# Retention output product: two passes over the heads merged into one, each head's accumulation group closed at once

**Profiler page.** The page is one execution under the profiler, slowest core; times in us unless marked ns, Lnnn a source line. Parts: engine busy times, 40 slices in busy tenths (PEclk is TensorE's granted clock), DMA queues, the critical chain, the costliest instruction groups (busy, mean ns, idle before and its releaser), DMA issues.

```text
span 3912.5 us, 44173 instructions
## 1 busy us (share of the span) xinstructions
PE 3652.3 (93%) x17330; PEld 2970.5 (76%) x17330; DVE 2179.1 (56%) x2115; ACT 901.7 (23%) x1003; POOL 1152.7 (29%) x505
## 2 busy tenths in 40 slices
PE   7878999998899999999999999998999799989997
PEld 5667778887787887777788888875688688877875
DVE  7698451275753664545321221354379988866646
ACT  3344221121122332212110000122322122234221
POOL 0000533343243222233343443441122121124432
PEclk9999999999899999999999999998999899999998
DMA  3234313352135665642111111123333455473421
GB/s 129 71 76 121 102 49 108 102 162 69 33 119 132 163 163 136 166 121 92 43 48 44 47 48 49 56 79 104 129 114 131 138 162 156 146 224 126 145 86 59
DMA packets 538866, 415.58 MB, mean 106 GB/s; under 512 B 33352, under 2 KB 496584, under 8 KB 538720
## 3 DMA queue, kind: packets, MB, share of 16 engines
q1 hardware_dynamic: 477168, 293.94, 27.4%
q10 hardware_dynamic: 61552, 119.65, 8.2%
HBM read 291.00 MB, written 120.16 MB: 105 GB/s over the span
## 4 chain that ended last, share of the span: by engine, by line
PE 75%; DVE 16%; DVEq 3%; ACT 2%; issue 2%; DMA 1%; SPq 0%; ACTq 0%; POOL 0%; POOLq 0%
PE proj_ps L444 65%; DVE WORK L1112 6%; DVE Hlo L591 1%; DVE Hlo L593 1%; PE mix_ps L1295 1%; ACT stage L472 1%; PE mix_ps L695 1%; DVEq L551 1%; DVE AUX L674 1%; PE proj_ps L1453 0%; DVE WORK L2563 0%; PE mix_ps L701 0%; PE mix_ps L1442 0%; PE proj_ps L2061 0%; DVEq L672 0%
## 5 line engine op out<-in xcount | busy, mean ns | idle before, releaser
L444 PE MATMUL proj_ps<-Hhi,w_hi 128*128 128x512 f32 x4144 | 1327.4, 402 | 110.9 <-DVE Hlo L591 59.2
L444 PE MATMUL proj_ps<-Hlo,w_hi 128*128 128x512 f32 x4144 | 1289.9, 393 | 0.0
L444 PE MATMUL proj_ps<-Hhi,w_lo 128*128 128x512 f32 x4144 | 1286.3, 392 | 0.0
L411 POOL TENSOR_TENSOR w_hi<-w_raw,zero_col 128x1024 fp32r<-128x1024 f32 (+2 forms) x225 | 430.0, 1911 | 2118.0 <-PE proj_ps L444 1616.5
L444 PEld LDWEIGHTS proj_ps<-Hhi,w_hi 128*128 128x128 f32 x4144 | 772.5, 190 | 309.2 <-issue 83.9
L444 PEld LDWEIGHTS proj_ps<-Hlo,w_hi 128*128 128x128 f32 x4144 | 785.4, 190 | 168.0
L444 PEld LDWEIGHTS proj_ps<-Hhi,w_lo 128*128 128x128 f32 x4144 | 784.6, 189 | 167.6
L414 POOL TENSOR_TENSOR w_lo<-w_raw,w_hi 128x1024 fp32r<-128x1024 f32 (+2 forms) x225 | 584.6, 2598 | 32.0
L1112 DVE SCALAR_TENSOR_TENSOR WORK<-WORK,param_cols 128x1024 f32<-128x1024 f32 x240 | 367.9, 1533 | 18.8
L401 POOL TENSOR_TENSOR w_lo<-w_raw,w_hi 128x1024 fp32r<-128x1024 f32 x48 | 136.0, 2832 | 558.7 <-ACT w_hi L395 558.7
L472 ACT ACTIVATE stage<-proj_ps 128x1024 f32<-128x1024 f32 x112 | 130.2, 1162 | 632.7 <-PE proj_ps L444 631.7
(11 more groups left out here) (421 smaller groups left out, 3545.4 us busy)
## 6 DMA issues: line engine op xcount, KB each, us to landing
w_raw<-in_w_in SPq DMA_DIRECT2D x101, 512.0 KB, 4.6
w_raw<-in_sgu_w_in SPq DMA_DIRECT2D x24, 512.0 KB, 3.8
w_raw<-in_w_out SPq DMA_DIRECT2D x24, 512.0 KB, 4.2
w_raw<-in_w_gate SPq DMA_DIRECT2D x22, 512.0 KB, 3.9
w_raw<-in_w_up SPq DMA_DIRECT2D x22, 512.0 KB, 3.8
w_raw<-in_s_w_in SPq DMA_DIRECT2D x16, 512.0 KB, 4.2
WORK<-mid_acs SPq DMA_DIRECT2D x8, 1024.0 KB, 16.5
mid_qkv<-stage ACTq DMA_DIRECT2D x16, 512.0 KB, 5.2
```

The source lines that it names most:

```text
L411: nc.gpsimd.tensor_tensor(whi[slot][:, 0:kt, :], w, zero_col[:, 0:1].unsqueeze(2).to_broadcast([P, kt, P]), ALU.add)
L444: mm = nc.tensor.matmul(ps[:, h * HALF:(h + 1) * HALF], a[slot][:, k, :], b[:, at + k, h * HALF:(h + 1) * HALF], start=(k == 0 and n == 0) ...
```

**Timings so far.**

| what | value |
|---|---|
| median of 3 timed runs | 3924.55 us (3914.24 to 16448.21) |
| time of the profiled execution | 3914.24 us |
| its span in the trace | 3912.5 us |
| mean granted clock of TensorE | 0.971 |
| TensorE matmul busy | 3652.3 us, 93% of the span |
| TensorE's share of the chain that ended last | 75% |
| retention stage, first values product to last normalization | about 1506 to 1757 us |

**Computes.**

```python
scores = jnp.einsum("bclhd,bcshd->bchls", qc, kc) * intra_decay
y_intra = jnp.einsum("bchls,bcshv->bclhv", scores, vc)
...
states = jnp.einsum("bclhd,lh,bclhv->bchdv", kc, k_decay, vc)
prev = chunk_state_scan(jnp.moveaxis(states, 1, 0), chunk_decay)
...
y_inter = jnp.einsum("bclhd,bchdv,lh->bclhv", qc, prev, q_decay)
y = (y_intra + y_inter).reshape(bsz, seqlen, RET_HEADS, RET_V_DIM)
```

**Patch.** Before, the 8 intra-chunk products ran first, and then the 8 inter-chunk products; in each of the two banks one `start` opened the bank for all its heads and one `stop` closed it. Now one loop goes over the heads: the intra-chunk product of a head opens that head's region and its inter-chunk product follows at once and closes it. The operands, the products, their number and the semaphore after the last of them are the same.

```diff
                 for h in range(RET_HEADS):
-                    at = (h % 2) * HALF + h // 2 * P
-                    nc.tensor.matmul(RT_Y[:, at:at + P], rt_s[:, at:at + P], rt_vt[:, h * P:(h + 1) * P],
-                                     start=(h < 2), stop=False, skip_group_check=True)
-                for h in range(RET_HEADS):
                     j = h // 2
                     at = (h % 2) * HALF + j * P
-                    mm = nc.tensor.matmul(RT_Y[:, at:at + P], j4(rt_qd)[half(h), j, :], j4(rt_prev)[half(h), j, :],
-                                          start=False, stop=(h >= RET_HEADS - 2), skip_group_check=True)
+                    o = RT_Y[:, at:at + P]
+                    nc.tensor.matmul(o, rt_s[:, at:at + P], rt_vt[:, h * P:(h + 1) * P], start=True, stop=False)
+                    mm = nc.tensor.matmul(o, j4(rt_qd)[half(h), j, :], j4(rt_prev)[half(h), j, :], start=False, stop=True)
                 mm.then_inc(S("mx_y"), 1)
```

**Outcome.** Slower: a run takes 0.94% more time than it did.

| what | before | changed |
|---|---|---|
| median time, us | 3921.91 | 3955.81 |
| time of the single executions, us | 3914.24 to 3924.55 | 3952.72 to 3957.66 |
| ratio to before | | 1.0094, 95% interval 1.0078 to 1.011 |
| span of the profiled execution, us | 3912.5 | 3958.0 |
| instructions | 44173 | 44173 |

(One execution of the kernel before took 16448.21 us; it is an outlier. The ratio leaves it out, the median does not; without it the median before is 3919.28 us. The ratio also takes in three further executions of the changed kernel, 3953.15 to 3960.33 us.)

A forecast was written before the change was run, and what follows sets the result against it. The prediction took TensorE's two trains to bound the retention stage. Lost overlap of 0.69 us a chunk, 5.5 us over 8 chunks, other effects priced at nothing, took 3924 us to 3929 us, range 3916 to 3940 us.

The forecast's parts named there:

- the stretch is bound by TensorE: Retention stage: TensorE works almost without a gap, both merged trains end the chain in all 8 chunks.
- ScalarE's wait: Retention stage: ScalarE waits for the last of both trains in each chunk, so what lengthens them reaches the end.
- the earlier closing of each head's group: Merged loop: closing each region at once gives nothing back, since the semaphore still comes after the last product.
- the short train: Inter-chunk product, 16 instructions in 1.09 us: 43 ns saved on each by overlap of the two row halves.
- a lost alternation of banks: Merged loop: the same rows' banks are alternated less often, priced at nothing.
- a 64-row product between two 128-row ones: Merged loop: the half product has no neighbour to overlap with and takes 111 ns instead of 68 ns.
- The term of 0.69 us a chunk: Merged loop: lost overlap of inter-chunk products, 16 times 43 ns a chunk, 5.5 us over 8 chunks.
- The prediction's own sum: Whole kernel: 5.5 us more, 0.14% of the time, from 3924 us to 3929 us.
- The strongest way to the other side: Merged loop: half-height operand needs no neighbour for 68 ns; 2.87 us a chunk, kernel stays 3924 us; no separate chance given.

**Why the prediction was wrong.**

It gave 3929 us, with a range of 3916 to 3940; the changed kernel took 3955.81 us. The direction was right, the size about six times too small: 5.5 us foreseen, 32 to 37 us measured.

The main cause of the measured slowdown: the merged loop changes between products with 128-row and with 64-row operands at every step, and each change costs TensorE about 0.19 us. With the inter-chunk operands taken at full height in the very same loop, the kernel took 3929.94 us where the kernel before took 3923.44, and the two lines took 3.57 us a chunk instead of 6.47. The kernel before groups all products of one height and pays for one change inside the two trains; the changed one pays for 15.

The Trainium skill has a rule for this: TensorEngine Tiling (Array Packing), section Key Properties, "Changing tiling mode (not just tile) drains the TensorE". The traces agree: after a change of height the first instruction starts 201 to 205 ns after its predecessor instead of 112, in both directions, while an instruction on the other row half starts 6 to 7 ns after the one before it.

Point by point:

- That the stretch is bound by TensorE, that all 8 chunks stand on the chain, and that what lengthens the trains goes to the end: right. The chunk period on the chain rose from 31.98 us (1693.41 to 1725.39) to 35.57 us (1689.26 to 1724.83), by 3.59 us, exactly what the two lines lost (6.47 - 2.88). The path was another than ScalarE's wait, though, from which the prediction argued: behind the outputs the chain goes on through TensorE's own state update and then the large product, and only in the first chunk of the kernel before through VectorE and ScalarE.
- That the semaphore after the last product makes the earlier closing of each head's group worth nothing: right. With the old start and stop marks in the merged order the kernel took 3954.06 us, as the changed one does.
- That the short train was quick because the two row halves overlap, and would lose that: right in kind. In the records the half products start in pairs, and with the four even heads' products put ahead of the four odd ones' in the kernel before, their train took 1.64 us instead of 1.09. Even and odd heads also write different banks, and no run parts the two; that a lost alternation of banks costs nothing, as the prediction had it, is therefore not shown.
- That a 64-row product between two 128-row ones runs at their pace ("I expect it at the 111 ns of the full one"): this step failed. It set the half product between two full ones at the pace of an undisturbed full train, and took over the price of the full products unchanged. Both came at 208 ns. The term of 0.69 us a chunk, 5.5 us in all, is what the loop costs when every product is of full height: there the lines took 3.57 us, 0.69 more than before, and the kernel was slower by a ratio of 1.0018. That it fits even there is partly luck: a pair every 112 ns is 56 ns a product, so the lost overlap is 0.89 us, and the 0.69 came out because the 1.09 us of the short train held a change of height (0.19 us) that the full-height loop has not. For the merged loop it misses the 15 changes of height at 0.193 us, 2.90 us a chunk. (The prediction's own sum, 3924.55 and 5.5 us, would be 3930 us, not 3929.)
- The sum as the runs give it: 14 more changes of height (2.70 us) and 8 more slots of 111.6 ns (a slot is a full instruction or a pair of half ones; 0.89 us) are 3.59 us a chunk, 28.7 us over 8 chunks. In the profiled executions the first chunk ran another 4.8 us longer at the lower clock, which makes 33.5 us; the whole stage, from the first values product to the last slice of the large product, took 251.5 us before and 286.2 after, 34.7 more. The medians are 32 to 37 us apart, depending on which executions of before are taken, so they agree with this but do not show whether the clock's part is in every execution.
- The strongest way to the other side, that a half-height operand is quick by itself and the kernel stays at 3924 us, did not hold: in the merged loop such a product took 208 ns.

Could it have been read before? Yes, in part. I divided 1.09 us by 16 and took 68 ns as the pace of a half product. But the train starts with a change of height: its first instruction begins 205 ns after the last full one, and the next pair another 207 ns later. Eight slots of 111.6 ns and one change of 0.193 us are 1.09 us. The mean hid a fixed cost at the seam, and the change multiplied the seams. The records of that train show it as well: the durations of its instructions had a median of 272 ns and a maximum of 373, and 373 is what the instructions right behind the seam have. In the changed kernel 373 is the median.

**What to carry to other kernels.**

Before reordering small matmuls, count the seams between products whose operands have different heights, and price them apart from the products: here 0.19 us each in plain float32 with 128 moving columns, more than a full instruction of 0.11 us. Group the products by height, and among half-height ones keep the two row halves by turns (here their banks took turns too); where heights must mix, groups of two heads already gave back most of the loss (1.18 us more a chunk than before instead of 3.59). A mean taken over a short train hides what its first instruction paid, so look at single starts at the seam when the change would make more of them.

**What the runs showed of the hardware that was not expected.**

- A change between 128-row and 64-row operands costs the same either way, 89 to 93 ns on the first instruction and 94 to 102 ns on the next one on the same rows, and shows up as busy time, not as a wait. The profile's idle column for these lines stayed at 0.0 and 1.3 us.
- A product with 64 rows among full ones was slower than one with 128 rows: 208 ns against 112 ns.
- It is not height alone. In the loop with every product at full height no height changes, and yet the state update behind it, with 128 rows and 64 columns in its stationary operand, starts 205 ns after the last 128-column product, and its second pair of instructions comes 153 ns after the first pair where later ones come 109 ns apart.
- The granted clock was at its lower level for 10 to 14 us in the first chunk of all four kernels that change height often (the changed one, the one with the old marks, the one that puts the half product behind another head's, and the one in pairs). In the other three it was so for only 3.4 us, before the output products began. With the old marks it was 0.50 and 0.86 in the two 8 us stretches from 1516 us, where the kernel before had 1.00 in both. It cost the changed kernel about 4.8 us. The cause stays open, and one trace speaks against the loop as what sets it off: with the heads in pairs the granted clock was down to 0.52 from 1518.8 to 1519.4 us, before the first output product at 1519.4, while TensorE stood idle.
- With the four even heads' 64-row products ahead of the four odd ones', three pairs of starts 4 to 6 ns apart appear in the train, the first at its fifth instruction. The sixth has the 373 ns of the first instruction on a row half. If it is that, an odd head's instruction started while three even ones ahead of it in the program had not.
